# Two norms of a three-layer kernel, done by whole sequence or by token block

## The chip, the cores and the metric

One core of a Trainium2 chip runs the whole program. Its engines work side by side: TensorE (PE in the rows; its weight loads are PEld) does matmuls and transposes into the eight PSUM banks, VectorE (DVE) and ScalarE (ACT) do elementwise work and move PSUM to SBUF, GpSimd (POOL) and SyncE (SP) here only issue DMAs. Each engine takes its instructions in order and waits on semaphores for the others. The metric is the device time of one execution in microseconds.

## The reference

All in float32, 256 tokens of width 1024. A first block mixes the tokens (an S5 branch and a gated branch), then attends to a memory, then runs a SwiGLU feed-forward; two further layers (the second with a mixture of experts) follow. What the change touches is in the middle of the first block:

```python
def rms_norm(x, g):
    y = x * lax.rsqrt(jnp.mean(x * x, axis=-1, keepdims=True) + EPS)
    return y * g

h = h + merged @ w_out[i]
h = h + memory_cross_attention(rms_norm(h, xattn_norm_g[i]), memn, w_q[i], w_k[i], w_v[i], w_xo[i])
h = h + swiglu(rms_norm(h, ffn_norm_g[i]), w_gate[i], w_up[i], w_down[i])
return rms_norm(h, final_norm_g)
```

Each of the first two `rms_norm` needs all 1024 columns of `h`, thus the last columns of the projection before it, and the matmuls behind it contract over all of those columns.

## The kernel before

**Tiling.** The tokens are two blocks `b` of 128 (`TB` = 2), `h` is kept as `h[:, b, 0:1024]`. Weights are streamed by SP through a ring of seven 1 MB slots, one chunk at a time; a slot is released (`chunk_used`) by the first matmul that uses its chunk. A `w_out`, `w_q` or `w_xo` chunk is all 1024 rows by 256 columns.

**Split operands.** From the mixer's output projection on, a float32 product is made of three matmuls in the format fp32r: both operands are split into a high part and a remainder. For weights ScalarE copies the chunk to `wp_h` (`wp_part`) and VectorE subtracts it to `wp_l` (`wp_rest`); two such pairs alternate, so that copy n waits until the unit that uses copy n-2 is done (`SPLIT`). The first feed-forward's weights go through `wf_part` and `wf_rest` in the same way with three pairs. For activations the pair is `xf_h`, `xf_l`.

**Units.** Every PSUM use is a unit of a list (`plan_units`), and unit n sits in bank n modulo 8. `open_unit` waits until the bank is free, `close_unit` says that it is full, `take_unit` waits for full and `free_unit` gives it back.

**A norm.** Behind the output projection TensorE does four units `out` 0 to 3, one of each chunk, with 24 matmuls for block 0 and 24 for block 1 in each (`split_b`). VectorE adds each to `h` (`residual`, L1751). After the last it takes the statistics of both blocks together (`stats`, L1686 to L1694: four `bn_stats` of 512 columns, two aggregates, three small steps on both blocks), ScalarE takes the root (`std`, L1259), VectorE the reciprocal (L1700) and the scaling of both blocks to `xn` (`scaled`, L1733), which is in the buffer that the trace calls `r_gb`. Only then TensorE transposes (`transposes`, L642): 16 of 128x128, four units, each with two column groups of both blocks. ScalarE copies each unit with the norm's gain to `xf_h` (`copy_xf`, L1391: eight of 128x256) and VectorE subtracts to `xf_l` (`xf_rest`, L1843: eight of 128x256). The q projection (`split_a`, L709) starts after the last remainder. Ahead of the first feed-forward (L822) all this is done again behind the units `xo`.

**Order.** Each engine's program is written out by hand. In the rest of the kernel two kinds of norm already go by block: those ahead of the two later layers' input projections (`t_in`) and behind their mixers (`last`, then `t_mid`).

## Time and profile before

| | |
|---|---|
| median of 3 runs | 2272.61 us (2268.06 to 2275.58) |
| profiled execution | 2271.9 us, its span 2270.1 us |
| TensorE busy | 2142.9 us, 94% of the span |
| VectorE busy | 1572.9 us, 69% |
| ScalarE busy | 1195.3 us, 53% |
| chain that ended last | PE 88%, DVE 5%, ACT 4%, issue 1% |

All times of the trace are us from the start of the span. A busy time is the time in which at least one instruction of the engine runs; matmuls overlap, so one lasts longer than the distance from one to the next. In the chain, "issue" is time in which the engine waited for nothing that the profile shows. The granted clock is 1.00 for 2.4 GHz and 0.50 for 1.2 GHz.

### The profile page before, as it was taken

How to read it: one execution, taken by the hardware profiler on the slowest of the kernel's cores; microseconds unless marked ns; L12 is line 12 of the kernel's file. 1: busy time of each engine (PE TensorE's matmuls, PEld its weight loads, DVE VectorE, ACT ScalarE, POOL GpSimd, SP SyncE). 2: the span in 40 equal slices, each digit the busy share in tenths (PEclk: the TensorE clock that was granted, in tenths of full speed). 3: DMA queues.
4: the chain of work that ended last, by engine and by line, in shares of the span. 5: the costliest groups of instructions: out<-in, count | busy, mean ns of one | idle time of the engine just before them, and what ended most of it. 6: DMA issues, size and time to landing. Idle time of an engine off the chain costs nothing.

```text
span 2270.1 us, 33147 instructions
## 1 busy us (share of the span) xinstructions
PE 2142.9 (94%) x12590; PEld 1875.5 (83%) x12590; DVE 1572.9 (69%) x1749; ACT 1195.3 (53%) x1215; POOL 9.8 (0%) x22
## 2 busy tenths in 40 slices
PE   7999988899898889998988999999999999999997
PEld 7888877799797789998877788888888888888885
DVE  8677343544636454454555888989898989899897
ACT  3200233333437433343552677777777777677774
POOL 0000000000000000000000000000000000000000
PEclk9999989899999989999998899999999999999998
DMA  7343432355463245555323698989898989989884
GB/s 300 140 149 111 147 117 97 122 186 185 157 246 117 93 149 186 186 186 201 134 89 116 271 371 344 367 345 367 341 365 341 367 350 362 371 336 370 351 357 161
DMA packets 76446, 542.02 MB, mean 239 GB/s; under 512 B 9152, under 2 KB 9296, under 8 KB 11968
## 3 DMA queue, kind: packets, MB, share of 16 engines
q1 hardware_dynamic: 72144, 524.32, 59.9%
q0 software_dynamic: 2080, 10.40, 1.2%
q10 hardware_dynamic: 2128, 5.93, 0.7%
q8 instruction: 73, 1.20, 0.2%
q14 instruction: 21, 0.17, 0.0%
HBM read 539.57 MB, written 1.05 MB: 238 GB/s over the span
## 4 chain that ended last, share of the span: by engine, by line
PE 88%; DVE 5%; ACT 4%; issue 1%; DMA 0%; DVEq 0%; ACTq 0%
PE psum L1178 13%; PE psum L822 11%; PE psum L1155 9%; PE psum L1159 9%; PE psum L1158 9%; PE psum L662 7%; PE psum L721 6%; PE psum L709 6%; PE psum L835 4%; PE psum L675 3%; PE psum L688 2%; PE psum L1121 2%; PE psum L1167 1%; ACT wp_h L1372 1%; PE psum L979 1%
## 5 line engine op out<-in xcount | busy, mean ns | idle before, releaser
L2210 DVE TENSOR_TENSOR w_l<-ring,w_h 128x2048 fp32r<-128x2048 f32 x338 | 773.2, 2290 | 115.5 <-ACT w_h L1358 108.9
L1358 ACT ACTIVATE w_h<-ring 128x2048 fp32r<-128x2048 f32 x338 | 647.5, 1916 | 138.9 <-PE psum L1155 95.4
L1155 PE MATMUL psum<-w_h,xe_h 128*128 128x512 f32 x896 | 359.8, 402 | 2.4 <-DVE xe_l L2294 2.4
L1159 PE MATMUL psum<-w_h,xe_l 128*128 128x512 f32 x896 | 350.6, 391 | 0.0
L1158 PE MATMUL psum<-w_l,xe_h 128*128 128x512 f32 x896 | 350.2, 391 | 0.0
L1851 DVE TENSOR_TENSOR wf_l<-ring,wf_h 128x2048 fp32r<-128x2048 f32 x66 | 151.2, 2291 | 156.5 <-ACT wf_h L1349 156.5
L1825 DVE TENSOR_TENSOR wp_l<-ring,wp_h 128x2048 fp32r<-128x2048 f32 x52 | 119.1, 2291 | 163.8 <-ACT wp_h L1372 163.8
L822 PE MATMUL psum<-xf_h,wf_h 128*128 128x256 f32 x704 | 200.9, 285 | 4.3 <-DVE xf_l L1843 2.4
L822 PE MATMUL psum<-xf_l,wf_h 128*128 128x256 f32 x704 | 200.6, 285 | 0.0
L822 PE MATMUL psum<-xf_h,wf_l 128*128 128x256 f32 x704 | 200.5, 285 | 0.0
L1155 PEld LDWEIGHTS psum<-w_h,xe_h 128*128 128x128 f32 x896 | 168.6, 188 | 38.2 <-DVE w_l L2210 3.9
L1159 PEld LDWEIGHTS psum<-w_h,xe_l 128*128 128x128 f32 x896 | 168.6, 188 | 36.2
L1158 PEld LDWEIGHTS psum<-w_l,xe_h 128*128 128x128 f32 x896 | 169.1, 189 | 32.3
L1349 ACT ACTIVATE wf_h<-ring 128x2048 fp32r<-128x2048 f32 x66 | 125.9, 1910 | 113.9 <-PE psum L835 58.5
L1372 ACT ACTIVATE wp_h<-ring 128x2048 fp32r<-128x2048 f32 x52 | 99.4, 1914 | 148.1 <-PE psum L721 78.3
L822 PEld LDWEIGHTS psum<-xf_h,wf_h 128*128 128x128 f32 x704 | 136.5, 194 | 5.8 <-DVE xf_l L1843 2.8
L1178 PE MATMUL psum<-w_h,eT_h 128*128 128x512 f32 x448 | 140.0, 394 | 0.0
L721 PE MATMUL psum<-wp_h,xf_h 128*128 128x256 f32 x384 | 114.5, 298 | 25.8 <-DVE xf_l L1859 12.9
L1178 PE MATMUL psum<-w_h,eT_l 128*128 128x512 f32 x448 | 138.4, 390 | 0.0
L1178 PE MATMUL psum<-w_l,eT_h 128*128 128x512 f32 x448 | 138.3, 390 | 0.0
L822 PEld LDWEIGHTS psum<-xf_l,wf_h 128*128 128x128 f32 x704 | 136.7, 194 | 0.7
L822 PEld LDWEIGHTS psum<-xf_h,wf_l 128*128 128x128 f32 x704 | 136.6, 194 | 0.0
(371 smaller groups left out, 3713.1 us busy)
## 6 DMA issues: line engine op xcount, KB each, us to landing
ring<-in_stream SPq DMA_DIRECT2D x499, 1024.0 KB, 5.8
big<-in_bc POOLq DMA_DIRECT2D x11, 512.0 KB, 7.6
big<-in_na_bias POOLq DMA_DIRECT2D x2, 2048.0 KB, 8.8
h<-in_x SPq DMA_DIRECT2D x2, 512.0 KB, 4.2
big<-in_mem ACTq DMA_DIRECT2D x1, 1024.0 KB, 12.2
big<-in_s_c ACTq DMA_DIRECT2D x1, 1024.0 KB, 13.2
r_k<-in_sgu_ln ACTq DMA_DIRECT2D x1, 1024.0 KB, 17.8
out_dram<-ysum ACTq DMA_DIRECT2D x1, 1024.0 KB, 4.0
```

Of the source, the lines that this page charges most:

```text
L662: last = nc.tensor.matmul(bank(unit)[:, j * TOK:(j + 1) * TOK], w[:, k, j * P:(j + 1) * P], act_T[:, k, :], start=(k == 0), stop=(k == KD ...
L709: last = nc.tensor.matmul(bank(unit)[:, j * TOK:(j + 1) * TOK], w[:, k, j * P:(j + 1) * P], x[:, k, :], start=(k == i == 0), stop=(k == KD ...
L721: last = nc.tensor.matmul(bank(unit)[:, at * 256:(at + 1) * 256], x[:, k, b * P:(b + 1) * P], w[:, k, :], start=(k == i == 0), stop=(k == ...
L822: last = nc.tensor.matmul(psum[:, ff_bank(name, b), j * TOK:(j + 1) * TOK], w[:, k, j * P:(j + 1) * P], x[:, k, :], start=(k == i == 0), s ...
L1155: first = nc.tensor.matmul(out, xe_h[:, k, :], wh[:, i, :], start=(k == 0), stop=False)
L1158: nc.tensor.matmul(out, xe_h[:, k, :], wl[:, i, :], start=False, stop=False)
L1159: last = nc.tensor.matmul(out, xe_l[:, k, :], wh[:, i, :], start=False, stop=(k == KD - 1))
L1178: last = nc.tensor.matmul(psum[:, 4 + c, :], x[:, s % 2, k, :], w[:, k, c * 512:(c + 1) * 512], start=(s == 0 and k == n == 0), stop=(s == ...
L1349: nc.scalar.activation(wf_h[:, n % SPLITS, :], ring[:, at % SLOTS, :], ACT.Copy).then_inc(wf_high, 1)
L1358: nc.scalar.activation(high, src, ACT.Copy).then_inc(w_high, 1)
L1851: V.tensor_tensor(wf_l[:, n % SPLITS, :], ring[:, at % SLOTS, :], wf_h[:, n % SPLITS, :].bitcast(F32), ALU.subtract).then_inc(wf_split, 1)
L2210: V.tensor_tensor(low, src, high.bitcast(F32), ALU.subtract).then_inc(w_split, 1)
```

## The change

Both norms go by token block. The last chunk of each projection is two units (`last_out` 0 and 1, `last_xo` 0 and 1), one of each token block. The statistics of the first 512 columns of both blocks are taken after the second residual. Then for each block in turn VectorE adds the last 256 columns, takes the other half of the statistics, and scales the block, with a semaphore `block_ready` of its own; TensorE transposes one block at a time (`block_transposes`: two units of four 128x128); ScalarE takes a root per block, and copies 16 of 128x128 in place of eight of 128x256; VectorE does 16 remainders of 128x128. ScalarE's copy of the weights of q chunk 1 goes from ahead of the root to behind the copies. Two units more shift the banks of all later units by one and then two. `xn_ready` counts two less everywhere.

```diff
@@ -137,7 +137,8 @@
 
 def split_plan():
 
-    out = [((("k8", "w_" + n, i)), (n, i)) for n in ("out", "q", "xo") for i in range(4)]
+    out = [((("k8", "w_" + n, i)), (n, i) if n == "q" or i < 3 else ("last_" + n, TB - 1))
+           for n in ("out", "q", "xo") for i in range(4)]
     for m in range(2):
         units = [(f"projb{m}", i) for i in range(5)] + [(f"{n}{m}", i) for n in ("qk", "ga", "gb") for i in range(4)]
         out += [(("k8", f"w_in_{m}", i), unit) for i, unit in enumerate(units)]
@@ -176,11 +177,13 @@
     add("glu", 2)
     u.append(("pb", 3))
     add("pa", 4)
-    add("out", 4)
+    add("out", 3)
+    add("last_out", TB)
     add("t_xattn", 4)
     add("q", 4)
     attention_units(u, "x", 4)
-    add("xo", 4)
+    add("xo", 3)
+    add("last_xo", TB)
     add("t_ffn", 4)
     for m in range(2):
         u += [(f"t_in{m}", 0), (f"t_in{m}", 1), (f"projb{m}", 0), (f"projb{m}", 1), (f"t_in{m}", 2), (f"t_in{m}", 3)]
...
@@ -731,6 +735,12 @@
                 for b in range(TB):
                     last = split_b_block(unit, chunk, b, b)
                 close_unit(last, unit)
+
+            def last_split_b(name, chunk):
+
+                for b in range(TB):
+                    open_unit(pe, (name, b))
+                    close_unit(split_b_block((name, b), chunk, b, 0), (name, b))
 
             def attention(name, heads, kd, q_of, k_of, v_of, dblocks):
                 g0 = head0[name]
@@ -1001,11 +1011,13 @@
             for c in range(2):
                 form_a4("pa", ("k4", "w_proj_a", c), yaT, 2 * c)
             pe.wait_ge(m_split, 4)
-            for i in range(4):
+            for i in range(3):
                 split_b(("out", i), ("k8", "w_out", i))
-
-            pe.wait_ge(xn_ready, 1)
-            transposes("t_xattn", xn)
+            last_split_b("last_out", ("k8", "w_out", 3))
+
+            for b in range(TB):
+                pe.wait_ge(block_ready, b + 1)
+                block_transposes("t_xattn", xn, b)
             evacuated(pe, ("t_xattn", 3))
             for i in range(4):
                 split_a(("q", i), ("k8", "w_q", i))
@@ -1014,10 +1026,12 @@
             attention("x", 4, 2, lambda i, k: qT[:, 2 * i + k, :], lambda i, k: kT[:, 2 * i + k, :],
                       lambda i, j, m: v_t[:, m, (2 * i + j) * P:(2 * i + j + 1) * P], 2)
             evacuated(pe, ("x_o", 3))
-            for i in range(4):
+            for i in range(3):
                 split_b(("xo", i), ("k8", "w_xo", i))
-            pe.wait_ge(xn_ready, 2)
-            transposes("t_ffn", xn)
+            last_split_b("last_xo", ("k8", "w_xo", 3))
+            for b in range(TB):
+                pe.wait_ge(block_ready, TB + b + 1)
+                block_transposes("t_ffn", xn, b)
             evacuated(pe, ("t_ffn", 3))
             ffn("ffn", UNIT_AT[("t_in0", 0)])
...
@@ -1378,18 +1392,15 @@
                     nc.scalar.activation(xf_h[:, 2 * i:2 * i + 2, :], gaT[:, 2 * i:2 * i + 2, :], ACT.Copy
                                          ).then_inc(xf_high, 1)
 
-            def copy_xf(u0, gain=None):
-
-                for u in range(4):
-                    take_unit(act, (u0, u))
-                    for j in range(2):
-                        k = 2 * u + j
-                        src = bank((u0, u))[:, j * TOK:(j + 1) * TOK]
-                        if gain is None:
-                            last = nc.scalar.activation(xf_h[:, k, :], src, ACT.Copy)
-                        else:
-                            last = nc.scalar.activation(xf_h[:, k, :], src, ACT.Identity,
-                                                        scale=gains[:, gain, k:k + 1])
+            def copy_xf_gain(u0, b, gain):
+
+                for half in range(2):
+                    u = (u0, 2 * b + half)
+                    take_unit(act, u)
+                    for j in range(4):
+                        k = 4 * half + j
+                        last = nc.scalar.activation(xf_h[:, k, b * P:(b + 1) * P], bank(u)[:, j * P:(j + 1) * P],
+                                                    ACT.Identity, scale=gains[:, gain, k:k + 1])
                     last.then_inc(xf_high, 1)
 
             def copy_xf_block(u0, b):
@@ -1505,11 +1516,14 @@
             for _ in range(2):
                 wp_part()
             merged_high(0)
-            for _ in range(4):
+            for _ in range(3):
                 wp_part()
             load_sqrt()
-            std()
-            copy_xf("t_xattn", 2)
+            for b in range(TB):
+                std_block(b)
+            for b in range(TB):
+                copy_xf_gain("t_xattn", b, 2)
+            wp_part()
             for i in range(4):
                 if i < 3:
                     wp_part()
@@ -1520,8 +1534,10 @@
             for n in range(SPLITS - 1):
                 wf_part("ffn", n)
             load_sqrt()
-            std()
-            copy_xf("t_ffn", 3)
+            for b in range(TB):
+                std_block(b)
+            for b in range(TB):
+                copy_xf_gain("t_ffn", b, 3)
             wf_part("ffn", SPLITS - 1)
             ffn("ffn")
             act.wait_ge(loads["bgate"], 16)
...
@@ -1859,9 +1868,38 @@
                     free_unit(V.tensor_tensor(quarter(xf_l, u), in_fours(bank((u0, u))),
                                               quarter(xf_h, u).bitcast(F32), ALU.subtract), (u0, u))
 
-            def xf_rest(u0, gain=None):
-                for u in range(4):
-                    xf_rest_of((u0, u), u0, u, gain)
+            def xf_rest_gain(u0, b, gain):
+
+                for half in range(2):
+                    u = (u0, 2 * b + half)
+                    take_unit(dve, u)
+                    dve.wait_ge(xf_high, 4 * XF_USES.index(u0) + 2 * b + half + 1)
+                    for j in range(4):
+                        k = 4 * half + j
+                        at = slice(b * P, (b + 1) * P)
+                        last = V.scalar_tensor_tensor(xf_l[:, k, at], bank(u)[:, j * P:(j + 1) * P],
+                                                      gains[:, gain, k:k + 1], xf_h[:, k, at].bitcast(F32),
+                                                      ALU.mult, ALU.subtract)
+                    free_unit(last, u)
+
+            def first_half_stats():
+
+                for b in range(TB):
+                    V.bn_stats(st[:, b, 0, :], h[:, b, 0:512])
+
+            def last_norm(name, u0, gain):
+
+                for b in range(TB):
+                    u = (name, b)
+                    take_unit(dve, u)
+                    hs = h[:, b, 768:1024]
+                    free_unit(V.tensor_tensor(hs, hs, bank(u)[:, 0:256], ALU.add), u)
+                    evacuated(dve, u)
+                    block_stats(h, b, True, EPS, (1,))
+                    block_rstd(b)
+                    V.tensor_scalar(xn[:, b, :], h[:, b, :], rstd[:, b:b + 1], None, ALU.mult).then_inc(block_ready, 1)
+                for b in range(TB):
+                    xf_rest_gain(u0, b, gain)
 
             def ffn(name):
                 f0 = ff0[name]
@@ -2080,30 +2118,29 @@
                 if i >= 1:
                     merged_rest("out", i - 1)
             merged_rest("out", 3)
-            for i in range(4):
+            for i in range(3):
                 if i < 2:
                     wp_rest()
                 residual(("out", i), i)
-                if i == 2:
-                    wp_rest()
-            evacuated(dve, ("out", 3))
-            stats(h, True, EPS)
-            scaled(xn, h, xn_ready)
+                if i == 1:
+                    evacuated(dve, ("out", 1))
+                    first_half_stats()
             wp_rest()
-            xf_rest("t_xattn", 2)
-            for _ in range(3):
+            evacuated(dve, ("out", 2))
+            last_norm("last_out", "t_xattn", 2)
+            for _ in range(4):
                 wp_rest()
             attention("x", 4)
-            for i in range(4):
-                if i < 3:
-                    wp_rest()
+            for i in range(3):
+                wp_rest()
                 residual(("xo", i), i)
-                if i >= 1 and i < 3:
+                if i == 1:
+                    evacuated(dve, ("xo", 1))
+                    first_half_stats()
+                if i >= 1:
                     wf_rest("ffn", i - 1)
-            evacuated(dve, ("xo", 3))
-            stats(h, True, EPS)
-            scaled(xn, h, xn_ready)
-            xf_rest("t_ffn", 3)
+            evacuated(dve, ("xo", 2))
+            last_norm("last_xo", "t_ffn", 3)
             wf_rest("ffn", SPLITS - 1)
             ffn("ffn")
```

The order on VectorE ahead of the q projection, before. `wp_l` is the remainder of a weight chunk (here q chunk 0), `r_gb` the scaled norm:

```order
L1825 TENSOR_TENSOR wp_l<-ring,wp_h 128x2048 [waits wp_high]
L1751 TENSOR_TENSOR h<-h,psum 128x2x256 [waits bank_full0]
L1686 BN_STATS st<-h 128x6 [waits bank_free0]
L1686 BN_STATS st<-h 128x6 x3
L1689 BN_AGGR mv<-st 128x2 [waits dve_step]
L1689 BN_AGGR mv<-st 128x2
L1692 TENSOR_TENSOR msq<-mv 128x2 [waits dve_step]
L1693 TENSOR_TENSOR msq<-msq,mv 128x2 [waits dve_step]
L1694 TENSOR_SCALAR ve<-msq 128x2 [waits dve_step]
L1700 RECIPROCAL rstd<-sd 128x2 [waits std_ready]
L1733 TENSOR_SCALAR r_gb<-h,rstd 128x1024 [waits dve_step]
L1733 TENSOR_SCALAR r_gb<-h,rstd 128x1024
```

And now:

```order
L1841 TENSOR_TENSOR wp_l<-ring,wp_h 128x2048 [waits wp_high]
L1896 TENSOR_TENSOR h<-h,psum 128x256 [waits bank_full0,bank_free7]
L1721 BN_STATS st<-h 128x6 [waits bank_free0]
L1723 BN_AGGR mv<-st 128x2 [waits dve_step]
L1726 TENSOR_TENSOR msq<-mv 128x1 [waits dve_step]
L1727 TENSOR_TENSOR msq<-msq,mv 128x1 [waits dve_step]
L1728 TENSOR_SCALAR ve<-msq 128x1 [waits dve_step]
L1735 RECIPROCAL rstd<-sd 128x1 [waits std_ready]
L1900 TENSOR_SCALAR r_gb<-h,rstd 128x1024 [waits dve_step]
L1896 TENSOR_TENSOR h<-h,psum 128x256 [waits bank_full1]
L1721 BN_STATS st<-h 128x6 [waits bank_free1]
L1723 BN_AGGR mv<-st 128x2 [waits dve_step]
```

The single residual on both blocks has become two on 128x256, and the whole series of statistics, reciprocal and scaling stands once behind each; block 1's residual is queued behind block 0's scaling, and block 0's behind the weight remainder.

The order on ScalarE at the same place, before; `wp_h` is the high part of a weight chunk (the first row is that of q chunk 1), `sd` the root:

```order
L1372 ACTIVATE wp_h<-ring 128x2048 [waits bank_full0,slot_full3]
L1262 ACT_TABLE_LOAD
L1262 ACTIVATE warm<-ones 128x1
L1259 ACTIVATE sd<-ve 128x2 [waits var_ready]
L1391 ACTIVATE xf_h<-psum,gains 128x256 [waits bank_full1]
L1391 ACTIVATE xf_h<-psum,gains 128x256
L1391 ACTIVATE xf_h<-psum,gains 128x256 [waits bank_full2]
L1391 ACTIVATE xf_h<-psum,gains 128x256
```

And now, from the roots on:

```order
L1281 ACTIVATE sd<-ve 128x1 [waits var_ready] x2
L1402 ACTIVATE xf_h<-psum,gains 128x128 [waits bank_full2]
L1402 ACTIVATE xf_h<-psum,gains 128x128 x3
L1402 ACTIVATE xf_h<-psum,gains 128x128 [waits bank_full3]
L1402 ACTIVATE xf_h<-psum,gains 128x128 x3
L1402 ACTIVATE xf_h<-psum,gains 128x128 [waits bank_full4]
L1402 ACTIVATE xf_h<-psum,gains 128x128 x3
L1402 ACTIVATE xf_h<-psum,gains 128x128 [waits bank_full5]
L1402 ACTIVATE xf_h<-psum,gains 128x128 x3
L1386 ACTIVATE wp_h<-ring 128x2048 [waits bank_full1,slot_full3]
```

The weights' copy left the place ahead of the root and stands behind all copies; both blocks' roots stand ahead of the first copy; the copies have half the columns and twice the number.

## Rows read from the trace of the kernel before

**Rows 1.** Busy us (instructions) by stretch: PE, PEld, DVE, ACT, POOL; granted clock; DMA share; GB/s.
```profile
297.10:318.80 21.70, 21.62 (x180) 21.42 (x179) 8.80 (x7) 5.75 (x3) 0.00 (x0) 1.00 0.48 181
318.70:330.30 11.60, 3.44 (x17) 3.18 (x16) 11.03 (x22) 6.85 (x12) 0.00 (x0) 0.71 0.00 0
```

**Rows 2.** VectorE in time: start, us, instruction, idle before, releaser.
```profile
318.76 0.69 DVE L1751 TENSOR_TENSOR h<-h,psum 128x512 f32<-128x512 f32 x1 [1.46 <-PE psum L721]
...
410.06 0.69 DVE L1751 TENSOR_TENSOR h<-h,psum 128x512 f32<-128x512 f32 x1 [4.86 <-PE psum L721]
```

**Rows 3.** Chain of waits, 318.5 to 330.6 us: start, us, what.
```profile
322.89 0.21 ACT sd L1259
...
323.33 1.41 DVE r_gb L1733 x2
324.75 2.11 DVE wp_l L1825
...
326.90 0.81 DVE xf_l L1843 x2
...
330.32 0.39 PE psum L709
```

**Rows 4.** Chain of waits, 409 to 422.5 us.
```profile
416.10 1.13 PE psum L642 x4
...
421.64 0.56 issue
422.20 0.35 PE psum L822
```

**Rows 5.** VectorE in time, last chunk of the dense layer's mixer.
```profile
819.34 0.41 DVE L2190 SCALAR_TENSOR_TENSOR h<-h,psum 128x256 f32<-128x256 f32 x1
819.78 0.69 DVE L1705 BATCH_NORM_STATS2 st<-h 128x6 f32<-128x512 f32 x1
820.51 0.21 DVE L1707 BATCH_NORM_AGGREGATE mv<-st 128x2 f32<-128x12 f32 x1
```

**Rows 6.** VectorE in time, the first norm of the kernel.
```profile
5.74 0.21 DVE L1707 BATCH_NORM_AGGREGATE mv<-st 128x2 f32<-128x12 f32 x1
5.98 0.16 DVE L1710 TENSOR_TENSOR msq<-mv 128x1 f32<-128x1 f32 x1
...
6.37 0.15 DVE L1712 TENSOR_SCALAR ve<-msq 128x1 f32<-128x1 f32 x1
...
8.64 0.75 DVE L1903 TENSOR_SCALAR r_gb<-h,rstd 128x1024 f32<-128x1024 f32 x1
```

**Rows 7.** TensorE in time, transposes of one token block.
```profile
828.82 1.97 PE L653 MATMUL psum<-ident,h 128*128 128x128 f32 x8 [3.30 <-DVE h L1728]
```

**Rows 8.** ScalarE in time, copies with a gain behind the first transposes.
```profile
10.73 2.69 ACT L1432 ACTIVATE xT<-psum,gains 128x128 f32<-128x128 f32 x10 [1.96 <-PE psum L653]
...
13.24 0.69 ACT L1432 ACTIVATE xT<-psum,gains 128x128 f32<-128x128 f32 x2
```

**Rows 9.** VectorE in time, two remainders of 128x512.
```profile
826.09 1.28 DVE L1859 TENSOR_TENSOR xf_l<-psum,xf_h 128x512 fp32r<-128x512 f32 x2
```

**Rows 10.** The page's costliest groups: line, engine, operation, count | busy, mean ns.
```profile
L1825 DVE TENSOR_TENSOR wp_l<-ring,wp_h 128x2048 fp32r<-128x2048 f32 x52 | 119.1, 2291 | 163.8 <-ACT wp_h L1372 163.8
...
L1372 ACT ACTIVATE wp_h<-ring 128x2048 fp32r<-128x2048 f32 x52 | 99.4, 1914 | 148.1 <-PE psum L721 78.3
```

**Rows 11.** Busy time and granted clock (third from last) in five stretches.
```profile
331.20:334.60 3.40, 3.40 (x18) 3.40 (x18) 0.00 (x0) 0.00 (x0) 0.00 (x0) 0.50 0.75 260
423.40:426.80 3.40, 3.40 (x18) 3.40 (x18) 1.38 (x1) 0.35 (x1) 0.00 (x0) 0.50 0.77 299
832.70:836.40 3.70, 3.69 (x17) 3.70 (x18) 2.29 (x1) 1.80 (x2) 0.00 (x0) 0.50 0.74 260
620.70:624.80 4.10, 4.09 (x19) 4.09 (x20) 1.31 (x2) 0.00 (x0) 2.46 (x5) 0.50 0.53 184
822.80:836.40 13.60, 7.63 (x33) 6.86 (x34) 9.49 (x13) 5.57 (x7) 1.05 (x2) 0.50 0.37 119
```

More of the change, by code:

```diff
@@ L411, in build @@
         x_ready = sem("x_ready")
+        block_ready = sem("block_ready")
         xn_ready = sem("xn_ready")
@@ L609, in norm_load @@
                                    ).then_inc(loads[("ln1", "ln2")[which]], 16)
-            pool.wait_ge(xn_ready, 4)
+            pool.wait_ge(xn_ready, 2)
             pool.dma_start(nabias, a["na_bias"][0]).then_inc(loads["nab"], 16)
-            norm_load(0, 0, 4)
-            norm_load(0, 1, 4)
-            norm_load(1, 0, 6)
+            norm_load(0, 0, 2)
+            norm_load(0, 1, 2)
+            norm_load(1, 0, 4)
             pool.wait_ge(down_done, 2 * FF_STEPS)
             pool.dma_start(nabias, a["na_bias"][1]).then_inc(loads["nab"], 16)
-            norm_load(1, 1, 8)
+            norm_load(1, 1, 6)
         @block.tensor
@@ L1091, in _ @@
             for b in range(TB):
-                pe.wait_ge(xn_ready, 9 + b)
+                pe.wait_ge(xn_ready, 7 + b)
                 block_transposes("t_mid1", h, b)
@@ L1831, in merged_rest, with xf_rest_of @@
                                 xf_h[:, 2 * i:2 * i + 2, :].bitcast(F32), ALU.subtract).then_inc(m_split, 1)
-            def xf_rest_of(unit, use, i, gain=None):
+            def xf_rest_of(unit, use, i):
                 take_unit(dve, unit)
@@ L1837, in xf_rest_of @@
                 high = xf_h[:, 2 * i:2 * i + 2, :].bitcast(F32)
-                if gain is None:
-                    last = V.tensor_tensor(xf_l[:, 2 * i:2 * i + 2, :], halves(bank(unit)), high, ALU.subtract)
-                else:
-                    for j in range(2):
-                        k = 2 * i + j
-                        last = V.scalar_tensor_tensor(xf_l[:, k, :], bank(unit)[:, j * TOK:(j + 1) * TOK],
-                                                      gains[:, gain, k:k + 1], high[:, j, :], ALU.mult, ALU.subtract)
-                free_unit(last, unit)
+                free_unit(V.tensor_tensor(xf_l[:, 2 * i:2 * i + 2, :], halves(bank(unit)), high, ALU.subtract), unit)
             def wf_rest(name, n):
@@ L2128, in _ @@
                                        ).then_inc(xn_ready, 1)
-            dve.wait_ge(xn_ready, 4)
+            dve.wait_ge(xn_ready, 2)
             dve.wait_ge(loads["consts"], 80)
```

8 lines of the change are left out of this document (4 added, 4 removed).

## The prediction

> **What bounds the kernel now.** I first asked the table of stretches where TensorE works and where it stands still. In a stretch of plain output projection it is busy for 21.62 of 21.70 us at full clock; in the 11.6 us behind the last output chunk of the first mixer it is busy for 3.44 us and VectorE for 11.03 [rows 1]. So around the change TensorE is the bound, except in two gaps in which it waits for a norm: one ahead of the q projection (gap A), one ahead of the first feed-forward (gap B). Next I read VectorE in order of time at the start of each gap. The last residual add begins at 318.76, 1.46 us after VectorE fell idle, and at 410.06, 4.86 us after it fell idle [rows 2]. Then the chain of waits through both gaps: the first q matmul starts at 330.32 and the first gate matmul at 422.20 [rows 3, 4]. Gap A is thus 11.56 us and gap B 12.14 us from residual to matmul. Nearly all of it is one series: residual, statistics, root, two scalings, transposes, copies. In gap A a weight split of 2.11 us also stands in it [rows 3]; in gap B there are 0.56 us of TensorE's own waits before the first gate matmul [rows 4].
>
> Both gaps end in work on which everything later hangs, so what is saved there should reach the end. The sum therefore is: new length of each gap, and the clock after it.
>
> **Cost of one block's norm.** The dense layer already does this by block, and its steps give start-to-start times: residual on 128x256 to statistics 0.44, to aggregate 0.73 [rows 5]; aggregate to square 0.24, square and sum to variance 0.39 [rows 6]; variance to root 0.20 (taken like the steps before it), root to scaling, with the reciprocal between, 0.44 [rows 3]. The scaling starts 2.44 us after the residual. It lasts 0.75 [rows 6], and as two of them take 1.41 [rows 3] VectorE is free for the next instruction 0.66 after its start: 3.10 us per block.
>
> **When the blocks can start.** A matmul takes 21.7/180 = 0.1206 us [rows 1], so half a chunk (24 matmuls) is 2.89 us: block 0 is ready 2.89 us before the old last residual. In gap B VectorE is idle by then (4.86 us): block 0 starts at 407.17 and block 1 at 410.27, only 0.21 late. In gap A VectorE still holds the weight split that is queued ahead, until 318.76 - 1.46 = 317.30. Block 0 then starts at 317.30 and block 1 at 320.40, 1.6 us after its chunk is there: the one place where the new order delays the path.
>
> **Gap A from there.** Block 1's root is over at 320.40 + 2.00 + 0.21 = 322.61, its scaling at 322.84 + 0.75 = 323.59. TensorE transposes block 0 before that, in time that was idle, and block 1 from 323.62: the first four in 1.13 [rows 4], all eight in 1.97 [rows 7], as in gaps where the clock is down, so 324.75 and 325.59. ScalarE has both roots ahead of all copies, so block 0's copies wait for block 1's root, though they could start earlier. Its 128x128 copies with a gain: ten in 2.69 and two in 0.69 [rows 8] make a pitch of 0.25 and a length of 0.44, so four take 1.19. Block 0's two units start at 322.62 and 323.62; block 1's at 324.77 (behind the transposes) and 325.77, over at 326.96. VectorE's 128x128 remainders aren't in this trace. Two of 128x256 take 0.81 [rows 3] and two plain subtractions of 128x512 take 1.28 [rows 9]; one of the latter being 0.69 long (as the adds of the same size in [rows 2]), the pitch is about 0.60 for 512 columns, and by the same slope 0.33 for 256 (one of 0.48 and a pitch of 0.33 are the 0.81) and 0.20 for 128, with a length of 0.34. Four take 0.94; the last four run from 327.00 to 327.94. First q matmul: 327.98 against 330.32, **2.3 us saved**.
>
> **Gap B.** The same steps from 410.27: root over 412.48, scaling over 413.46, transposes 414.62 and 415.46, copies from 412.49, the last unit 415.64 to 416.83, remainders to 417.81, and 0.04 + 0.56 us [rows 4] before the first matmul: 418.41 against 422.20, **3.8 us saved**.
>
> **What else moves.** The first-half statistics (two per norm) sit where VectorE waits for the next chunk or its weights. Costed at nothing; uncovered they would be 1.3 us each time. The weight copy of q chunk 1 goes behind the copies: 1.91 on ScalarE and 2.29 on VectorE [rows 10], from 326.8 to about 331.1, hidden by q chunk 0, 48 matmuls or 5.8 us from 327.98. The slack is 2.7 us; without that cover each us late would cost one. TensorE, ScalarE and VectorE issue the same weights in the same order otherwise, SP is released by the same first matmul of a chunk, and POOL's waits only change their numbers. The block waits that are added: VectorE's for half a chunk (behind it only this norm), ScalarE's second root (behind it block 0's copies, already in the sum), TensorE's for block 1 (behind it only q or the gate).
>
> **The clock.** After both gaps the granted clock is at the lower level (1.2 GHz) for 3.4 us of matmuls [rows 11]. Behind the two norms that already go by block, it is down from the first matmul for 3.7 and 4.1 us [rows 11]. A matmul then takes 4.1/19 = 0.216 against 0.121 us, so a us at the lower level loses 0.44 us. Half a us more in each gap: 0.2 us twice. It can end either way, since where it starts depends on what TensorE did in the gap: from none of the 3.4 us (a gain of 1.5 per gap) to some 3 us more (a loss of 1.5).
>
> **Sum.** 2.3 + 3.8 - 0.4 = 5.7 us from the profiled execution's 2271.9 (its span of 2270.1 and 1.8 around it): **2266.2 us**. The median of the runs, 2272.61, is 0.7 higher; they spread over 7.5 us.
>
> **Bounds of the unseen.** If ScalarE's copies didn't overlap at all (0.44 each, 7.0 for 16), gap A ends at 330.7 and gap B at 421.1: a gain of 0.7, with the clock 0.3. If VectorE's remainders cost as much as those of 128x256 (0.41 each), A ends at 330.4 and B at 420.9: 1.2, with the clock 0.8. I take 0.25 and 0.20: the first is a row of the same shape, the second the slope through three sizes. They can't be much cheaper, so the other end is the sum itself plus the clock's 3.0.
>
> For the copies the row of the same shape shows 0.25 us from one to the next [rows 8]. The Trainium skill ("ScalarE: Activation LUTs", section "What ACT_TABLE_LOAD costs") gives a fixed 186 ns, 0.833 ns per column, 93 ns more for a pointer operand and 93 ns of overlap, which is an estimate of 0.29 us for 128 columns with a gain. By that the last copy is over some 0.5 us later in each gap, and the sum would be 2267.2.
>
> **Rivals.**
> 1. *The small moves cost like big ones*: 16 copies and 16 remainders replace 8 and 8 at one price per instruction. For it: two 128x256 remainders overlap little (0.81 for two). Against it: ten copies in 2.69. Times 2271.1 to 2271.6. The Trainium skill ("VectorE: DVE Perf Modes", section "The TRN2 errata — SBUF-src ops pay a fixed extra latency per instruction") is on this side: a fixed cost for every instruction, and the advice to use tiles of at least 512 columns.
> 2. *The clock stays up*: transposes of block 0 directly behind the last matmul break the long standstill, and 3.4 us at the lower level go in both gaps. For it: gaps shorter by a fifth and by a third. Against it: the dense norm by block, whose matmuls start at the lower level. 2271.9 - 6.1 - 3.0 = 2262.8.
> 3. *Slower: the clock stays down*. In the old gaps 16 transposes stand together; cut into 8 and 8 with standstills between, they may leave the clock down for long. The dense norm by block shows 13.6 us of it [rows 11]. If so much fell on matmuls behind each gap, 2 x 10.2 x 0.44 = 9.0 us are lost: 2274.8. It decides from 14 us more in the two gaps together. Against it: only 3.7 of the 13.6 us fell on matmuls [rows 11].
> 4. *The saving is lost later*, in a stage that ScalarE, VectorE or a transfer paces: 2271.9. Against it: TensorE is busy for the whole of the first stretches behind both gaps [rows 11].
>
> **Chances.** Forecast 0.53 (own range 2264 to 2268.5), rival 1 0.15, rival 2 0.20, rival 3 0.05, rival 4 0.07. Under 0.3% (6.8 us) nothing can be told from no change. Faster by more, below 2265.1: rival 2 and a quarter of the forecast, 0.33. Slower by more: the half of rival 3 beyond its middle, 0.03. Between: 0.64. The range of 8 in 10 goes from 2262 (rival 2) to 2271.5 (rival 1).
>
> **What would show it.** Right: q starts 9.2 us and the first gate 8.4 us after the old place of the last residual; block 1's residual starts directly behind block 0's scaling; four remainders take under 1 us; the last thing before q is ScalarE's fourth unit. Wrong: copies or remainders of 0.4 us; VectorE idle between the blocks; q chunk 1 waiting for its split; a stretch at the lower clock after the gaps other than 3.4 to 4.1 us; the same saving given back in the feed-forward.

## The result, and the profile after

| | before | changed | ratio, 95% interval |
|---|---|---|---|
| first measurement, median | 2273.70 us | 2262.92 us (2258.60 to 2270.20, 7 runs) | 0.9965 [0.9948, 0.9981] |
| again, beside experiments | 2272.37 us | 2268.35 us (2258.14 to 2270.58, 12 runs) | 0.9978 [0.9962, 0.9994] |
| profiled execution | 2271.9 us | 2270.2 us, its span 2268.4 us | |

The change is worth 5 to 8 us by the two ratios; their intervals reach from 1.4 to 11.8 us, and both lie below 1. Both medians lie inside the predicted range of 2262.0 to 2271.5; the forecast was 2266.2. Of the 0.3% that the prediction takes as the least that can be told from no change, one ratio is just beyond and the other, at 0.22%, short. The pair of profiled executions, alone, would have shown 1.7 us. One of the 36 runs of the kernel before that belong to the second row took 12025.75 us and is left out of its ratio.

On the page of the changed kernel the busy times and the chain's shares hardly move:

```profile
PE 2144.6 (95%) x12590; PEld 1876.3 (83%) x12590; DVE 1577.0 (70%) x1775; ACT 1196.4 (53%) x1233; POOL 9.8 (0%) x22
...
PE 88%; DVE 6%; ACT 4%; issue 2%; DMA 0%; DVEq 0%; ACTq 0%
```

So the gaps have to be read one by one. Below, a gap runs from the end of the last residual unit's matmuls (0.04 us ahead of the old residual's start) to the first matmul of the projection behind it: 11.60 us (gap A) and 12.18 us (gap B) before, 9.21 and 8.19 us after. The chain of waits of the changed kernel through gap A, where the last unit ends at 320.61 (start us, us, what), answers to [rows 3]:

```profile
319.11 0.42 DVE h L1896
...
321.54 0.75 DVE r_gb L1900
322.29 0.34 DVE h L1896
...
324.21 0.20 ACT sd L1281
324.41 1.04 ACT xf_h L1402 x4
...
325.54 0.99 DVE xf_l L1880 x4
...
328.65 1.13 DVE xf_l L1880 x4
329.78 0.04 issue
329.82 1.22 PE psum L713 x4
```

The weight split that stood in the middle of the old gap is gone from it, and the two blocks' norms follow each other on VectorE without a hole. The end is a ladder of sixteen remainders. In VectorE's, ScalarE's and TensorE's own order in time (start, length, instruction, idle before and its releaser) these rows stand around it:

```profile
316.90 2.29 DVE L1841 TENSOR_TENSOR wp_l<-ring,wp_h 128x2048 fp32r<-128x2048 f32 x1 [0.96 <-ACT wp_h L1386]
319.11 0.41 DVE L1896 TENSOR_TENSOR h<-h,psum 128x256 f32<-128x256 f32 x1
...
324.64 0.75 DVE L1900 TENSOR_SCALAR r_gb<-h,rstd 128x1024 f32<-128x1024 f32 x1
325.54 4.23 DVE L1880 SCALAR_TENSOR_TENSOR xf_l<-psum,gains,xf_h 128x128 fp32r<-128x128 f32 x16
...
324.32 4.22 ACT L1402 ACTIVATE xf_h<-psum,gains 128x128 fp32r<-128x128 f32 x16
...
322.35 1.09 PE L657 MATMUL psum<-ident,r_gb 128*128 128x128 f32 x8 [1.74 <-DVE r_gb L1900]
325.45 1.09 PE L657 MATMUL psum<-ident,r_gb 128*128 128x128 f32 x8 [2.01 <-DVE r_gb L1900]
```

The first remainder starts at 325.54, 0.15 us after the end of block 1's scaling. What released it, in the chain above, is ScalarE: block 1's root at 324.21 and then the four copies of block 0's first unit. Block 0 was transposed by 323.44, but on ScalarE both roots stand ahead of all copies, as the prediction had noted. From there the remainders run back to back, and nothing between them is a wait; the sixteen are the path. Copying block 0 ahead of block 1's root would win some 0.2 us here, an estimate: VectorE took 0.67 us from the start of block 0's scaling to its next instruction, so the first remainder could start at 325.31. No run tries it. Gap B of the same kernel ends alike, where [rows 4] had 0.56 us of issue:

```profile
418.08 1.13 DVE xf_l L1880 x4
419.21 0.35 issue
419.55 1.62 PE psum L832 x6
```

The windows of the changed kernel (busy us and instructions of PE, PEld, DVE, ACT, POOL; granted clock; DMA share; GB/s) give gap A, what follows it, gap B, what follows it:

```profile
320.60:329.80 9.20, 2.20 (x17) 1.71 (x16) 8.17 (x29) 5.79 (x19) 0.00 (x0) 0.82 0.00 0
329.80:333.30 3.50, 3.48 (x16) 3.48 (x17) 2.29 (x1) 0.53 (x1) 0.00 (x0) 0.50 0.44 133
411.30:419.50 8.20, 2.78 (x17) 2.09 (x16) 7.27 (x25) 5.86 (x18) 0.00 (x0) 0.74 0.00 0
419.50:425.60 6.10, 6.05 (x28) 6.08 (x29) 2.29 (x1) 1.54 (x2) 0.00 (x0) 0.51 0.50 172
```

In the old gap A the clock was 0.71 [rows 1]. Now it falls later in the gap: the transposes of block 0 run at 2.4 GHz in both gaps, those of block 1 in gap A too. The matmuls behind gap B then run at 1.2 GHz for 6.0 us, where before there were 3.4 [rows 11].

**Where the profiled executions lost the rest.** The gaps give back 6.4 us and the clock behind them takes 1.2 (2.7 us more at the lower level, at the 0.44 per us of the prediction): 5.2 us, against 1.7 between the two executions. The missing 3.5 us are not in the gaps or just behind them. Of them 1.9 lie ahead of gap A, where the last unit ends at 320.61 and no longer at 318.72, and 1.8 between the gaps, where the way from the first q matmul to the end of the last `xo` unit took 81.54 us instead of 79.70; behind gap B 0.2 came back. Two windows off the change, one in cross attention and one in the dense layer, show what differs from execution to execution. In the kernel before they read:

```profile
365.00:385.00 20.00, 13.31 (x58) 10.70 (x57) 6.61 (x13) 6.41 (x11) 0.00 (x0) 0.83 0.05 12
700.00:805.00 105.00, 89.29 (x597) 76.59 (x596) 56.42 (x82) 57.35 (x127) 0.00 (x0) 0.97 0.27 94
```

In the changed kernel:

```profile
365.00:385.00 20.00, 13.31 (x45) 10.21 (x44) 5.29 (x13) 6.41 (x11) 0.00 (x0) 0.66 0.00 0
700.00:805.00 105.00, 89.53 (x573) 77.02 (x573) 55.91 (x81) 55.58 (x127) 0.00 (x0) 0.93 0.26 91
```

In the second profiled execution of the changed kernel (2259.98 us):

```profile
365.00:385.00 20.00, 13.31 (x62) 10.88 (x61) 7.16 (x13) 6.41 (x11) 0.00 (x0) 0.83 0.08 23
700.00:805.00 105.00, 91.77 (x641) 80.03 (x642) 58.99 (x84) 57.52 (x127) 0.00 (x0) 1.00 0.31 109
```

One and the same kernel has 0.66 in one execution and 0.83 in the other in cross attention, 0.93 and 1.00 over 105 us of the dense layer, in which the change does nothing; their gaps are 9.21 and 9.22, 8.19 and 8.26 us, and their times differ by 10.2 us. The way between the gaps is 79.57 us in the second, as in the kernel before. The runs of one kernel spread over 12 us. So a step of 1 us is read from the gap's length below and not from the times, and only the ratios over many runs say what the change is worth.

### The profile page after: what moved, and what is told of

Its sections match the earlier page's. It is cut to its first block, busy times and chain, and to the rows that moved or that the text cites. A ratio compares the mean times of both kernels' runs of the same rounds, so it can differ in the third digit from the quotient of the medians.

```text
span 2268.4 us, 33197 instructions
## 1 busy us (share of the span) xinstructions
PE 2144.6 (95%) x12590; PEld 1876.3 (83%) x12590; DVE 1577.0 (70%) x1775; ACT 1196.4 (53%) x1233; POOL 9.8 (0%) x22
## 4 chain that ended last, share of the span: by engine, by line
PE 88%; DVE 6%; ACT 4%; issue 2%; DMA 0%; DVEq 0%; ACTq 0%
PE psum L1192 13%; PE psum L832 11%; PE psum L1169 9%; PE psum L1173 9%; PE psum L1172 9%; PE psum L666 7%; PE psum L713 6%; PE psum L725 6%; PE psum L845 4%; PE psum L679 3%; PE psum L692 3%; PE psum L1135 2%; PE psum L1181 1%; ACT wp_h L1386 1%; PE psum L989 1%
```

## The experiments

All gaps, as defined above; "half clock behind" is the time at 1.2 GHz from the first matmul behind the gap on, by the clock records of the profiled execution. The last two columns are over all runs; a ratio is to runs of the kernel before beside them. The experiments ran in three groups, each on one chip: e1 to e4; e5, e8, e10 and the changed kernel again; e6, e7, e11 and e12. Ratios across groups are compared with more caution.

| kernel | gap A | gap B | half clock behind A, B | median us | ratio to before |
|---|---|---|---|---|---|
| before | 11.60 | 12.18 | 3.4, 3.4 | 2272.4 | 1 |
| changed | 9.21 | 8.19 | 3.5, 6.0 | 2262.92 | 0.9965 [0.9948, 0.9981] |
| changed, again | 9.22 | 8.26 | 3.8, 4.7 | 2268.35 | 0.9978 [0.9962, 0.9994] |
| e1 first gap only | 9.44 | 12.07 | 4.8, 3.4 | 2266.21 | 0.9978 [0.9961, 0.9995] |
| e2 second gap only | 11.67 | 8.59 | 3.4, 5.2 | 2265.04 | 0.9970 [0.9955, 0.9986] |
| e3 moves whole | 10.41 | 9.40 | 5.8, 3.4 | 2269.41 | 0.9989 [0.9978, 1.0001] |
| e7 small moves only | 19.78 | 13.28 | 3.6, 4.3 | 2283.35 | 1.0060 [1.0037, 1.0084] |
| e6 copy ahead | 12.36 | 8.49 | 4.2, 4.6 | 2268.87 | 0.9983 [0.9967, 0.9998] |
| e4 dummies | 9.21 | 8.25 | 3.4, 0 | 2259.81 | 0.9947 [0.9934, 0.9960] |
| e10 before, with dummies | 11.43 | 11.52 | 0, 0 | 2265.04 | 0.9985 [0.9971, 0.9998] |
| e5 early q | 8.53 | 8.50 | 4.8, 4.8 | 2259.13 | 0.9958 [0.9945, 0.9972] |
| e11 start on half | 8.41 | 8.50 | 4.9, 4.8 | 2264.48 | 0.9971 [0.9958, 0.9984] |
| e8 dummies, early q | 8.29 | 8.23 | 3.4, 0 | 2258.27 | 0.9955 [0.9940, 0.9970] |
| e12 all three | 7.24 | 8.18 | 0, 0 | 2263.19 | 0.9961 [0.9946, 0.9975] |

**The two gaps by themselves (e1, e2).** One norm goes by block and the other stays whole, as before:

```diff
 e1, ahead of the feed-forward (e2: the same ahead of cross attention)
-            last_norm("last_xo", "t_ffn", 3)
+            stats(h, True, EPS)
+            scaled(xn, h, block_ready)
+            xf_rest("t_ffn", 3)
```

> Only the norm ahead of cross attention goes by token block, the one ahead of the feed-forward is as before. Theory (the saving is the sum of two shorter gaps): the first gap is 9.2 us from last residual unit to first q matmul as in the changed kernel, the second 12.1 us as before, and the time is 2.4 us less than before. Rival (the measured difference of some 8 us holds more than the gaps, for instance from the shifted PSUM banks or a different clock in later stages): about half of 8 us, 4 us, or all of it.

> Only the norm ahead of the feed-forward goes by token block. Theory: first gap 11.6 us as before, second 8.2 us, time 3.8 us less than before; with the first alone it adds up to the 6.2 us by which the two gaps shrank. Rival (more than the gaps): more than 4 us less, or the two don't add up.

The gaps shrink by 2.2 and 3.6 us, each where its norm was changed, and the other stays where it was. The ratios, 0.9978 and 0.9970, multiply to 0.9948; both measurements of the whole change lie above that, inside the product of the intervals (0.9916 to 0.9981).

In the times each took more than its gap, 5.0 and 6.8 us by the ratios, so the rival of both expectations (more than the gaps) is not excluded by them. The mean granted clock goes the same way: 0.9737 and 0.9742 over the runs of e1 and e2, 0.9718 over those of the kernel before on that chip. Within the runs of one kernel 0.001 of clock goes with some 1.76 us (a fit over the runs of all kernels). Brought to one clock by that, e1 is 1.6 us below the kernel before, e2 2.5, and the changed kernel in its second measurement 4.0. This is an estimate; by it the two parts add up, and none holds more than its gaps give. Why the clock was higher in these runs stays open.

In both of these executions the clock was down in block 1's transposes, as the prediction had assumed. So e1's chain of waits through the end of gap A, below, is the case that the prediction worked out. Its pieces are block 1's first four transposes, ScalarE's copies of them, and eight remainders:

```profile
326.57 1.13 PE psum L656 x4
...
327.72 1.15 ACT xf_h L1409 x4
...
328.96 0.99 DVE xf_l L1897 x4
...
330.01 1.13 DVE xf_l L1897 x4
...
331.18 1.01 PE psum L712 x3
```

**The two parts of the change (e3, e7).** e3 keeps the last residual, the statistics and the scale by block, and moves the whole sequence at once; e7 is the opposite.

```diff
 e3
-                pe.wait_ge(block_ready, b + 1)
-                block_transposes("t_xattn", xn, b)
+            pe.wait_ge(block_ready, TB)
+            transposes("t_xattn", xn)
...
 e7
-            last_norm("last_xo", "t_ffn", 3)
+            stats(h, True, EPS)
+            scaled(xn, h, block_ready)
+            for b in range(TB):
+                xf_rest_gain("t_ffn", b, 3)
```

> Residual, statistics, root and scaling by block as in the change; transposes, copies and remainders on both blocks together as before (8 copies and 8 remainders of 128x256). Theory (the serial statistics and the moves each give a part): the scaling of block 1 ends 4.8 us (first gap) and 3.5 us (second) after the last residual unit, then 5.5 and 6.1 us for transposes, copies and remainders as in the kernel before: gaps of 10.3 and 9.6 us, time 3.8 us less than before. Rival (the small moves cost like big ones, so that the whole gain is in the statistics): gaps of 9.2 and 8.2 us or less, time like the changed kernel or better.

> The other half of the change alone: last residual unit, statistics and scale for the whole sequence as before, and only the transposes by block with copies and remainders of 128 columns. Theory: by themselves the small moves cost: the first copy waits for four transposes instead of two, and 16 remainders back to back take 4.2 us where 8 remainders of 256 columns take 2.6, so the gaps grow from 11.6 and 12.2 us to 12.3 to 12.8 and 12.6 to 13.2; together with the kernel that has only the statistics by block (10.4 and 9.4) this shows that the two parts are not a sum: the small moves pay only where block 0's stand beside block 1's norm. Time: 1 to 2 us over the kernel before, ratio 1.000 to 1.001. Rival: the parts add, the small moves give here what the statistics by block lack of the whole change (1.2 us in each gap), and the gaps are 10.4 and 11.0 us.

e3 came out as the theory had it: 10.41 and 9.40 us, half of the gain of gap A and 70% of that of gap B; the interval of its ratio holds 1, so the times alone do not tell it from the kernel before. e7 answers in gap B alone: 13.28 us, 1.1 over the kernel before and 2.3 over the 11.0 that adding the parts would give. So the small moves cost 1.1 us there when nothing lies beside them, and gain 1.2 us on top of e3 when block 0's stand beside block 1's norm. The price is VectorE's own: sixteen remainders of 128 columns took 4.22 us in e7's gap A, where their copies were long over, and eight of 256 back to back 3.22 in e10 (not the 2.6 of the expectation). In its gap A, 19.78 us, e7 does not test the parts: it joins VectorE's old order (the split of q chunk 1 ahead of the remainders) to ScalarE's new one (its copy behind all copies of the norm), and VectorE waits for that copy with the remainders queued behind:

```profile
335.49 2.29 DVE L1835 TENSOR_TENSOR wp_l<-ring,wp_h 128x2048 fp32r<-128x2048 f32 x1 [7.27 <-ACT wp_h L1382]
```

That was not expected, and it shows that the copy on ScalarE and its split on VectorE belong together when one of them is moved behind the norm.

**The copy that was moved (e6).**

```diff
-            for _ in range(3):
+            for _ in range(4):
                 wp_part()
             load_sqrt()
...
-            wp_part()
```

> The changed kernel with one line moved: ScalarE's copy of q's second weight chunk stands ahead of the load of the root's table and of the roots again, where the kernel before has it, and not behind the last block's copies. Theory: the copy may start only when the last output unit's matmuls are through (its buffer is theirs), takes 2.0 us, and the table load behind it 1.3 us, so block 0's root, which in the changed kernel starts 0.5 us after the last unit, starts 3.5 us after it; VectorE waits 3 us for it, block 1 follows 3 us late, and the first gap goes from 9.2 to 12.2 us, above the 11.6 of before. The second gap stays at 8.2. Time: 3 us over the changed kernel, ratio 0.998 to 0.999. Rival: the copy and the load fit beside block 0's residual and statistics, the root is less than 1 us late, and moving the copy was no needed part of the change: gap 9.2 to 10 us.

Gap A is 12.36 us, 0.76 more than before the change. ScalarE in order of time, where the last unit ends at 322.04:

```profile
322.14 1.91 ACT L1386 ACTIVATE wp_h<-ring 128x2048 fp32r<-128x2048 f32 x1 [3.84 <-PE psum L725]
324.06 1.28 ACT L1276 ACT_TABLE_LOAD   x1
...
325.47 0.19 ACT L1281 ACTIVATE sd<-ve 128x1 f32<-128x1 f32 x1
```

Block 0's root starts 3.4 us after the last unit, where the changed kernel has it 0.5 us after (321.11). One weight copy in the wrong place would have cost the whole gain of this gap and more. The ratio, 0.9983, does not resolve the 3 us from the changed kernel's.

**The clock by itself (e4, e10).** Transposes of the identity into a bank that is free then, whose results are used by nothing, fill TensorE's waits: in e4 16 and 14 behind the block transposes of the changed kernel, in e10 44 and 14 around the transposes of the kernel before.

```diff
+                filler(("q", 0), (16, 14)[b])
...
+            def filler(unit, n):
+                open_unit(pe, unit)
+                for k in range(n):
+                    nc.tensor.transpose(bank(unit)[:, k % 4 * P:(k % 4 + 1) * P], ident[:, :], ident[:, :])
```

> The changed kernel, and TensorE also transposes the identity into a bank that is free (16 times behind the transposes of block 0, 14 times behind those of block 1, in both gaps); the results of these are overwritten. Theory (the clock falls because TensorE stands still in the gaps, and the 3.5 us and 6.1 us of half clock behind them cost 1.5 and 2.7 us): behind the gaps the granted clock is at its full level or down for less than 2 us, the gaps stay 9.2 and 8.2 us, time 2 to 4 us less than the changed kernel. Rival (the level behind a gap doesn't follow from what TensorE does inside it): half clock for 3 to 6 us as before, time the same as the changed kernel, or up to 1.5 us more per gap where the fillers run at half clock and end after the last remainder.

> The kernel before, with only dummy transposes of the identity added to its two gaps: 44 ahead of the wait for the normalized sequence and 14 behind the real transposes, nothing else changed. Theory: the clock's share and the gap's share are separate. TensorE keeps its full clock, so the real transposes take 2.2 us and not 3.4, which shortens each gap by 0.5 to 1.2 us, and the 3.4 us of half clock behind each gap go (1.7 us of time each): 4.4 to 5.8 us in all, ratio 0.9974 to 0.9981; and its ratio times the changed kernel's (0.9965) gives about that of the changed kernel with dummies (0.9947). Rival 1: the dummies do nothing by themselves, the fast time of the changed kernel with dummies was its shorter gaps at a lucky clock, and this one is within 0.1% of before. Rival 2: they hold up the real transposes or the clock falls later instead, and the time is that of before or above.

Windows of e4 (gap A and what follows it, gap B and what follows it):

```profile
320.10:329.30 9.20, 5.47 (x47) 5.00 (x47) 8.13 (x29) 5.83 (x19) 0.00 (x0) 1.00 0.00 0
329.30:332.80 3.50, 3.50 (x22) 3.50 (x23) 2.29 (x1) 0.51 (x1) 0.00 (x0) 0.72 0.53 166
408.90:417.20 8.30, 5.52 (x48) 5.05 (x47) 7.28 (x25) 5.96 (x18) 0.00 (x0) 1.00 0.00 0
417.20:423.30 6.10, 6.10 (x51) 6.10 (x52) 2.29 (x1) 1.56 (x3) 0.00 (x0) 1.00 0.47 175
```

The two windows of e10 that follow its gaps:

```profile
333.40:336.80 3.40, 3.40 (x28) 3.40 (x29) 0.00 (x0) 0.00 (x0) 0.00 (x0) 1.00 0.50 154
...
424.90:428.30 3.40, 3.40 (x29) 3.40 (x30) 2.29 (x1) 1.32 (x2) 0.00 (x0) 1.00 0.54 164
```

TensorE holds 2.4 GHz through all four gaps and no gap becomes longer by more than 0.06 us; only behind e4's gap A the clock still falls, for 3.4 us. The times fit two separate effects, without proving it: e10, with old gaps and the clock kept, has 0.9985 (3.4 us, where 4.4 to 5.8 were expected), the changed kernel 0.9965 and 0.9978, and the products, 0.9950 and 0.9963, lie near e4's 0.9947, whose interval ends at 0.9960. In e10 gap A shrinks by only 0.17 us, below the 0.5 expected, although the transposes take 1.97 us and not 3.42: in both kernels VectorE's first remainder stands behind the weight split of [rows 3] and starts 8.2 us into the gap, and only what follows becomes a little shorter. In gap B, where the split does not stand, it is 0.66.

**Block 0 earlier, and a start on half (e5, e11).** In e5 q's first weight chunk is split into memory that lies free, so that VectorE's part of it can stand ahead of the third residual. In e11 q's first 12 matmuls wait for the first half of block 1's remainders alone.

```diff
 e5
+            if n == 4:
+                return wf_h[:, 0, :], wf_h[:, 1, :]
...
-                elif n >= 2:
+                elif n >= 2 and n != 4:
...
 e11
-            evacuated(pe, ("t_xattn", 3))
+            evacuated(pe, ("t_xattn", 2))
...
+                        if half and j == 0 and k == KD // 2:
+                            evacuated(pe, half)
```

> The changed kernel, with the split of q's first weight chunk written into a half of the feed-forward's buffer that lies free at that time, so that it no longer waits for the third output unit's matmuls and VectorE's half of it stands ahead of the third residual instead of between the last norm's blocks. Theory: block 0 of the first gap was held by that split (2 us of VectorE ending 1.6 us before the last unit's first half could have been taken up later), so its residual starts about 1 us earlier against the end of the last unit, the two blocks then follow as in the second gap, and the gap goes from 9.2 to 8.2 or 8.3 us: 0.9 us less than the changed kernel, 0.0004 in the ratio, which only the gap's length in the trace can show. Rival: the ladder of copies and remainders behind the second block (4.2 us) sets the gap whatever block 0 does, and it stays at 9.2 us.

> The changed kernel, in which q's first matmuls wait for the first half of block 1's remainders alone (rows 0 to 511 of the transposed sequence), and those from the fifth row block on for the second half. Theory: in the first gap the last four of 16 remainders on VectorE (1.13 us) are all that TensorE waits for at the end; they now lie beside q's first 12 matmuls (1.4 us), and the gap goes from 9.2 to 8.1 us with no new wait behind it. Time: 1.1 us under the changed kernel, 0.0005 in the ratio, which the gap shows and the times hardly. Rival: q's second weight chunk is then late (its split over ends 2.8 us behind q's first matmul in the changed kernel), or TensorE's own wait of 0.3 us comes twice, and less than half of it is kept.

Block 0's residual starts 2.43 us ahead of the last unit's end in e5 (1.50 in the changed kernel), 0.93 earlier, and block 1's residual 0.68 behind it and not 1.60. In both executions the clock was down in block 1's transposes, so e1's 9.44 us is the fair comparison: 8.53 saves 0.91 and 8.41 saves 1.03. TensorE does not stop behind e11's early start; it is busy for 19.08 of the next 19.10 us. In the times, e11's ratio is the changed kernel's. e5's is 0.9958, more than 0.9 us can give; on the same chip the mean granted clock over its 12 runs was 0.9756 and over the changed kernel's 0.9728. Why it was higher stays open.

**Together (e8, e12).**

> The changed kernel with both additions: the early split of q's first weight chunk, and 30 transposes of the identity into a free bank between the block transposes of each of the two gaps, which compute nothing that is used. Theory: both gaps are 8.2 us long, TensorE stays at full clock through them and behind them, and the time is 0.9 us below the kernel with the dummy transposes alone: 2258 to 2260 us, ratio 0.994 to 0.995. Rival: the dummy transposes hold the real ones back once block 0 is early, the gaps are 9 us or more, and nothing is won over the kernel with the dummies alone.

> The changed kernel with the early split of q's first weight chunk, the dummy transposes in both gaps, and q's first matmuls waiting for half of the last remainders. Theory: first gap 7.1 to 7.3 us, second 8.2, TensorE at full clock through both: 1 us below the kernel with the first two, 2255 to 2260 us, ratio 0.993 to 0.996. Rival: the early start of q meets a weight chunk that is not split yet, and the time is that of the kernel with the first two.

The gaps came out as expected, 8.29 and 8.23, 7.24 and 8.18. e8's median lies in the 2258 to 2260 us of its expectation, e12's 2263.19 above its 2255 to 2260. e12's gap A ends behind the twelfth remainder, at full clock:

```profile
326.92 1.13 DVE xf_l L1892 x4
328.05 0.04 issue
328.09 0.98 PE psum L723 x6
```

And the window of e12 that follows it:

```profile
328.10:331.60 3.50, 3.50 (x29) 3.50 (x30) 2.90 (x5) 1.54 (x1) 0.00 (x0) 1.00 0.49 159
```

The times do not rank them: 0.9947, 0.9955 and 0.9961 for e4, e8 and e12 have intervals that overlap, and the 2 us that e12's gap A has over e4's do not show. Each interval lies below 1; beside the changed kernel, on one chip, e8 has 2258.27 against 2268.35, though the intervals of the two ratios still touch (0.9962 to 0.9970). That the dummies keep the clock up is shown by the granted clock in every gap; in time it shows in e10 against the kernel before, whose interval ends at 0.9998. That the best of the three is faster than the others is not shown.

## Why the prediction came out as it did

**One block's norm, 3.10 us: right.** Block 0's residual starts at 319.11 and block 1's at 322.21, directly behind the scaling. **Block 1 late by 1.6 us in gap A and 0.2 in gap B: right** (1.60 from 320.61, 0.28 from 411.36), and the cause in gap A was the weight split (316.90, 2.29 long) behind which block 0's residual starts at 319.11; e5 took it away and the 0.9 us came.

**The remainders: mis-sized.** The prediction took a pitch of 0.20 us and 0.94 for four from a slope through three sizes. The trace has sixteen in 4.23, a pitch of 0.26, and 1.13 for the last four. That is the failed term: with the clock down, the case worked out, gap A is 9.44 (e1) and not 9.26, gap B 8.50 to 8.59 (e5, e2) and not 8.39. The slope, 0.13 us per 128 columns, was right, the point that it started from was not. The 0.81 us for two of 128x256 [rows 3] is a piece of the chain, which stops 0.04 us before the next pair starts. The last pair of the same chain, with no pair behind it, shows both whole:

```profile
329.40 0.88 DVE xf_l L1843 x2
```

With 0.48 for one, the second starts 0.40 us after the first, and not 0.33; the same slope from there gives 0.27 for 128 columns. The Trainium skill ("VectorE: DVE Perf Modes", section "The TRN2 errata — SBUF-src ops pay a fixed extra latency per instruction") has a table with 120 cycles plus one per column at 0.96 GHz for a PSUM source: an estimate of 0.26 us for 128 columns, with which the trace agrees. The prediction drew on that section for rival 1, but not on this figure.

**The copies, pitch 0.25: right.** Sixteen take 4.22 us; the 0.29 that the prediction worked out from the other page of the Trainium skill ("ScalarE: Activation LUTs", section "What ACT_TABLE_LOAD costs") is not what the trace shows.

**What ends the gap: wrong in part.** The prediction let four transposes at half clock, ScalarE's copies and four remainders follow each other, with ScalarE's fourth unit the last thing before the final remainders. In no trace does the chain run so. Where the clock was down in block 1's transposes (e1, e2, e5, e6), it goes over the transposes, the copies of the third unit and eight remainders; in e1 ScalarE's fourth unit is over 0.12 us before the last four start. In the changed kernel's own execution block 1's transposes in gap A ran at full clock (1.09 us and not 1.97), and sixteen remainders set the end, begun when ScalarE, held by block 1's root, had copied block 0's first unit. Gap A is 9.44 us by the first path and 9.21 by the second. From the old residual's place that is 9.17 against a forecast of 9.22, and this closeness is luck: the remainders were slower than assumed and the transposes quicker. TensorE's own 0.56 us ahead of the gate were 0.35 here and 0.45 in e2; gap B is 8.15 from there, forecast 8.35.

**The clock: right in sign, too small.** Forecast was 0.4 us lost; 1.2 and 0.8 were lost in the two profiled executions of the changed kernel, most of it behind gap B (6.0 and 4.7 us at half clock against 3.4). The bounds, from 1.5 gained per gap to 1.5 lost, held it. With this the two gaps together are worth 5.2 us in the one execution and 5.5 in the other, forecast 5.7. The first measurement's ratio stands for 8.0 us, more than that; its runs had a mean granted clock of 0.9744, those of the second, with 5.0 us, 0.9728. That the first median came out below the forecast is thus no merit of the sum.

**What costs nothing: right.** The split of q chunk 1 ends 2.8 us behind q's first matmul, with TensorE busy for 19.18 of the 19.20 us from there. Behind the first-half statistics VectorE stands idle for 0.96 us ahead of gap A and 1.80 us ahead of gap B, so they are covered. e6 shows what the copy's old place would have cost.

**The rivals.** Rival 1 (small moves at the price of big ones) falls with the pitches, 0.25 and 0.26 us against 0.40 for a remainder of twice the columns. Rival 2 (the clock stays up) does not hold for the change, but e4 and e10 show that it can be made to hold. Rival 3 (10 us more at half clock in each gap) falls: 2.6 us were the most. Rival 4 (lost later) falls too, TensorE being busy behind both gaps; the 1.8 us that the first profiled execution lost between the gaps, the next one did not lose.

## What to carry to other kernels

Cutting a norm in two pays where the first half's moves lie beside the second half's arithmetic; the same small moves without that cover cost 1.1 us (e7) and not a gain. Before an instruction is made smaller, take the time from one start to the next of the same instruction from rows in order of time, not from a piece of the chain, and look which engine's ladder is then the last. Where executions differ by more than the change, read the stretch that was changed, and ask of the rest only whether it runs the same instructions at another clock.

## What the runs showed of the hardware

- Transposes that nobody uses kept TensorE at 2.4 GHz through waits of 7 to 12 us in the gaps of four kernels, and lengthened the gaps that they fill by 0.06 us at most: e4's are 9.21 and 8.25 us, the changed kernel's 9.21 and 8.19.
- A shorter standstill did not mean less half clock behind it: 6.0 us behind a gap of 8.19 us with 2.78 us of TensorE's work in it, 3.4 us behind one of 12.18.
- A remainder (one operand in PSUM, one in SBUF, float32) starts 0.26 us after the one before it for 128 columns and 0.40 for 256, so half the columns cost 65% of the time.
- The granted clock over a whole run ranged from 0.970 to 0.977 for one kernel, without any change to it: 2270.2 us at 0.971 and 2258.6 us at 0.977.
